# Recurrent mixers: sums and outputs taken out of the scan's turns, native fp32 projections, and attention heads in pairs

### Which function is being tuned?

```
def step(S, inp):
    r_t, w_t, k_t, v_t, a_t, b_t = inp
    sa = einsum('bhvk,bhk->bhv', S, a_t)
    S = S * w_t + sa * b_t + v_t * k_t          # outer products
    return S, einsum('bhvk,bhk->bhv', S, r_t)
```

### What does the change do?

Three things are done. The projections of the recurrent mixers use h and the weights as they are in fp32, eight products a tile. In the scan, the products with v (`U0`) are made in the second level of the inverse; in a turn only the state's part of U is made and added to it, in two banks by the parity of the head; the state is kept for all four chunks, and the outputs of all chunks are made after the last turn. The picks are laid out anew: one in each of the last three levels, one behind each copy or pair of sums. In the attention of the first block two heads make one group: their products with the values alternate between the two halves of the array's columns and leave PSUM in one copy.

```
 def pe_mix2
-                    w = pe_split_next(pe, S2)
-                    pe_split_tile(pe, S2, w, 0, P, T, width < P)
-                    pe_split_tile(pe, S2, w, P, width, T)
+                    w = by_k(stream.next(pe))
+                    pe_tiles(pe, w, KD, [(0, P, T), (P, width, T)], lambda k, n: hT[:, k, 0:n], width < P)
...
                 if lev == 1:
+                    pe.wait_ge(freed["A"][tokens % 4], pe.frees(tokens))
+                    for tt in range(2):
+                        j = pe.take("A")
+                        pe.wait_ge(freed["A"][j % 4], pe.opens(j))
+                        for h in range(HEADS_R):
+                            for o in BLOCKS:
+                                ins = pe.eng.matmul(banks["A"][j % 4][o, 64 * h:64 * h + 64], prod[o, 2 * h + tt, 2, :],
+                                                    tok[o, 4 + tt, 64 * h:64 * h + 64], start=True, stop=True)
+                        ins.then_inc(full["A"][j % 4], 1)
                     pe.wait_ge(v_pe, pe.next(v_pe))
...
             for ci in range(T // RC):
+                tt, o = ci // 2, BLOCKS[ci % 2]
+                if ci:
+                    two_u = [pe.take("V") for _ in range(2)]
+                    for j in two_u:
+                        pe.wait_ge(freed["V"][j % 4], pe.opens(j))
+                    pe.wait_ge(v_pe, pe.next(v_pe))
+                    for h in range(HEADS_R):
+                        j = two_u[h % 2]
+                        ins = pe.eng.matmul(banks["V"][j % 4][o, duo(h)], AR[half(h), h // 2, ci, 0, :], S[half(h), ci, duo(h)],
+                                            start=True, stop=True)
+                        if h >= HEADS_R - 2:
+                            ins.then_inc(full["V"][j % 4], 1)
+                j = pe.take("V")
+                pe.wait_ge(freed["V"][j % 4], pe.opens(j))
+                if ci < T // RC - 1:
+                    grow = pe.take("V")
+                    pe.wait_ge(freed["V"][grow % 4], pe.opens(grow))
+                    for h in range(HEADS_R):
+                        pe.eng.matmul(banks["V"][grow % 4][half(h), duo(h)], tok[o, 2 + tt, col(h)], tok[o, 4 + tt, col(h)],
+                                      start=h < 2, stop=False)
+                for i, h in enumerate((0, 2, 4, 1, 3, 5)):
+                    if ci and i in (0, 3):
+                        pe.wait_ge(freed["V"][two_u[h % 2] % 4], pe.frees(two_u[h % 2]))
+                    ins = pe.eng.matmul(banks["V"][j % 4][o, col(h)], XTh[o, 2 * h + tt, :], (U if ci else U0)[o, tt, col(h)],
+                                        start=True, stop=True)
+                ins.then_inc(full["V"][j % 4], 1)
+                pe.wait_ge(freed["V"][j % 4], pe.frees(j))
+                if ci < T // RC - 1:
+                    for h in range(HEADS_R):
+                        ins = pe.eng.matmul(banks["V"][grow % 4][half(h), duo(h)], tok[o, tt, col(h)], SA[o, tt, col(h)],
+                                            start=False, stop=h >= HEADS_R - 2)
+                    ins.then_inc(full["V"][grow % 4], 1)
+            chunks = [pe.take("A") for _ in range(T // RC)]
...
+            for tt in range(2):
+                for h in range(0, HEADS_R, 2):
+                    for part, lhs in ((1, SA[:, tt]), (3, tok[:, 4 + tt])):
+                        for b, o in enumerate(BLOCKS):
+                            for hh in (h, h + 1):
+                                ins = pe.eng.matmul(banks["A"][chunks[2 * tt + b] % 4][half(hh), duo(hh)], lhs[o, col(hh)],
+                                                    prod[o, 2 * hh + tt, part, :], start=h == 0 and part == 1,
+                                                    stop=tt + b == 0 and h == HEADS_R - 2 and part == 3)
...
+            for ci in range(1, T // RC):
+                j = chunks[ci]
                 for h in range(HEADS_R):
+                    ins = pe.eng.matmul(banks["A"][j % 4][half(h), duo(h)], S[half(h), ci, duo(h)], AR[half(h), h // 2, ci, 1, :],
+                                        start=False, stop=h >= HEADS_R - 2)
                 ins.then_inc(full["A"][j % 4], 1)
 def vec_mix2, the turns
+                if lev >= 3:
+                    picks = vec_pick(v, picks, 1)
...
+                    for odd in range(2):
...
+                        E.tensor_tensor(U[o, tt, :].rearrange(by_head, e=64)[:, heads, :],
+                                        banks["V"][j % 4][o, 0:192].rearrange(by_head, e=64),
+                                        U0[o, tt, :].rearrange(by_head, e=64)[:, heads, :], ALU.add).then_inc(freed["V"][j % 4], 1)
...
+                    picks = vec_pick(v, picks, 1)
...
+                E.tensor_copy(SA[o, tt, :], banks["V"][j % 4][o, 0:384]).then_inc(freed["V"][j % 4], 1)
+                v.wait_ge(freed["V"][j % 4], v.frees(j))
+                picks = vec_pick(v, picks, 1)
 def pe_att
-                    for c, val in enumerate(gs[g]["vals"]):
-                        ins = pe.eng.matmul(bank[r, 0:n], val, W["pT"][:, g % 2, c, 0:n], start=c == 0,
-                                            stop=c == len(gs[g]["vals"]) - 1)
+                    last = len(gs[g]["heads"][0][1]) - 1
+                    for c in range(last + 1):
+                        for i, (r, vals) in enumerate(gs[g]["heads"]):
+                            ins = pe.eng.matmul(bank[r, 0:T], vals[c], W["pT"][:, g % 2, c, T * i:T * i + T], start=c == 0,
+                                                stop=c == last)
 the streams of the engines
-                act_norm(act, T, None, SPLIT2[l])
+                act_norm(act, T, None)
-                vec_norm(v, T, None, f"nm_{l}", SPLIT2[l])
+                vec_norm(v, T, None, f"nm_{l}")
-                pool_rest(g, SPLIT2[l], 14)
```

More of the change, by code:

```diff
@@ L897, in pe_att @@
                     bank = banks["A"][jo % 4]
-                    n = P * len(gs[g]["units"])
-                    r = gs[g]["rows"]
-                    for c, val in enumerate(gs[g]["vals"]):
-                        ins = pe.eng.matmul(bank[r, 0:n], val, W["pT"][:, g % 2, c, 0:n], start=c == 0,
-                                            stop=c == len(gs[g]["vals"]) - 1)
+                    last = len(gs[g]["heads"][0][1]) - 1
[3 more added lines that the diff above has]
+                                                stop=c == last)
                     ins.then_inc(full["A"][jo % 4], 1)
@@ L953, in act_att @@
                     act.wait_ge(full["A"][j % 4], act.fills(j))
-                    act.eng.activation(gs[g]["dst"], banks["A"][j % 4][gs[g]["rows"], 0:P * len(gs[g]["units"])],
+                    act.eng.activation(gs[g]["dst"], banks["A"][j % 4][:, 0:T],
                                        ACT.Copy).then_inc(freed["A"][j % 4], 1)
@@ L1033, in build @@
         W0["pn"], e1 = room(e1, DEEP, TC)
-        W0["pT"], e1 = room(e1, 2, 4 * T)
+        W0["pT"], e1 = room(e1, 2, 4 * TC)
         W0["pT"] = W0["pT"].rearrange("p g (c q) -> p g c q", c=4)
@@ L1054, in att0 @@
                 kts = range(4) if side == 0 else range(2, 4)
[L1055 to L1065, removed]
+                for t in range(4):
+                    r = slice(64 * (t // 2), 64 * (t // 2) + 64)
+                    units, heads = [], []
+                    for h in (2 * t, 2 * t + 1):
+                        for qt in range(2):
+                            q0 = T * side + P * qt
+                            units.append({"maps": [[(fm0[r, AQ + h % 4, q0:q0 + P], fm0[r, AK, k0:k0 + nk])]], "nk": nk,
+                                          "scale": 0.125, "sink": par("sink", h),
+                                          "mask": cat["amask"][:, qt * T:(qt + 1) * T] if side == 0 else None})
+                        heads.append((slice(64 * (h % 2), 64 * (h % 2) + 64), [vt0[:, kt, r] for kt in kts]))
+                    gs.append({"units": units, "heads": heads, "dst": yT[:, t, T * side:T * side + T]})
                 for h in range(4):
@@ L1072, in att0 @@
                         units.append({"maps": maps, "nk": nk, "scale": 0.125, "sink": None, "mask": None})
-                    gs.append({"units": units, "rows": slice(0, P), "dst": yT[:, 4 + h, T * side:T * side + T],
-                               "vals": [vt0[:, kt, 128 + 128 * h:256 + 128 * h] for kt in kts]})
+                    gs.append({"units": units, "dst": yT[:, 4 + h, T * side:T * side + T],
+                               "heads": [(slice(0, P), [vt0[:, kt, 128 + 128 * h:256 + 128 * h] for kt in kts])]})
             return gs
@@ L1082, in build @@
         vt1, f0 = room(f0, 4, 512)
-        bias1, _ = room(16000, 16, T)
+        bias1, _ = room(18176, 16, T)
         sq1, f1_ = room(f0, 2, 3 * TC)
@@ L1091, in build @@
         W1["pn"], g0 = room(g0, DEEP, TC)
-        W1["pT"], g0 = room(g0, 2, 4 * T)
+        W1["pT"], g0 = room(g0, 2, 4 * TC)
         W1["pT"] = W1["pT"].rearrange("p g (c q) -> p g c q", c=4)
         W1["st"], g0 = room(g0, DEEP, 8)
```

(138 more changed lines are left out.)

### Where does the old version spend its time?

One profiled execution on the slowest core, in us unless ns is written; L12 is line 12 of the kernel. 1 busy time (PEld: TensorE's weight loads), 2 busy tenths in 40 slices (PEclk: granted clock), 3 DMA queues, 4 the chain that ended last, 5 costly groups with the idle time before them and its releaser, 6 DMA issues.

```text
span 3677.6 us, 52012 instructions
## 1 busy us (share of the span) xinstructions
PE 3346.3 (91%) x21112; PEld 2756.8 (75%) x21112; DVE 1709.1 (46%) x2245; ACT 1296.1 (35%) x1878; POOL 196.3 (5%) x53
## 2 busy tenths in 40 slices
PE   5999989998999899999999999988689999786898
PEld 3787757554888688876537999977579999775698
DVE  2232358663333433333544555537645555375454
ACT  3222243553222322223234444443234443431343
POOL 0000022000000000000000000043000000430000
PEclk8999989999999999999989999989699999885999
DMA  6433411562222122212203444531025455210253
GB/s 269 172 126 137 173 57 68 186 227 80 93 101 91 69 103 92 101 71 103 80 1 137 177 158 173 182 115 59 1 104 183 149 183 181 106 59 1 93 182 115
DMA packets 60544, 437.30 MB, mean 119 GB/s; under 512 B 6608, under 2 KB 7888, under 8 KB 8016
## 3 DMA queue, kind: packets, MB, share of 16 engines
q1 hardware_dynamic: 59216, 424.70, 31.8%
q10 hardware_dynamic: 864, 5.80, 0.4%
q0 software_dynamic: 288, 4.29, 0.3%
HBM read 433.72 MB, written 1.05 MB: 118 GB/s over the span
## 4 chain that ended last, share of the span: by engine, by line
PE 82%; DVE 11%; ACT 4%; issue 1%; DMA 1%; POOL 0%; DVEq 0%; ACTq 0%; SPq 0%
PE bankV L522 27%; PE bankA L522 27%; PE bankA L455 7%; PE bankA L369 5%; PE bankV L455 4%; PE bankV L878 3%; PE bankA L901 2%; DVE arena L789 2%; PE bankA L890 1%; ACT arena L317 1%; DVE arena L417 1%; PE bankV L1558 1%; DVE arena L425 1%; DMA ring<-in_stream 1%; DVE arena L793 1%
## 5 line engine op out<-in xcount | busy, mean ns | idle before, releaser
L400 DVE TENSOR_TENSOR w_lo<-ring,w_hi 128x2048 fp32r<-128x2048 f32 x264 | 605.2, 2292 | 879.0 <-ACT w_hi L394 872.9
L394 ACT ACTIVATE w_hi<-ring 128x2048 fp32r<-128x2048 f32 x264 | 503.9, 1909 | 502.0 <-PE bankA L522 416.1
L522 PE MATMUL bankA<-h_hi,w_lo 128*128 128x256 f32 (+2 forms) x1408 | 472.7, 336 | 54.4 <-DVE h_lo L434 54.3
L522 PE MATMUL bankA<-h_lo,w_hi 128*128 128x256 f32 (+2 forms) x1408 | 463.1, 329 | 0.0
L522 PE MATMUL bankA<-h_hi,w_hi 128*128 128x256 f32 (+2 forms) x1408 | 462.9, 329 | 0.0
L522 PE MATMUL bankV<-h_hi,w_lo 128*128 128x256 f32 (+2 forms) x1408 | 456.1, 324 | 0.8 <-DVE w_lo L400 0.8
L522 PE MATMUL bankV<-h_hi,w_hi 128*128 128x256 f32 (+2 forms) x1408 | 454.3, 323 | 0.0
L522 PE MATMUL bankV<-h_lo,w_hi 128*128 128x256 f32 (+2 forms) x1408 | 454.3, 323 | 0.0
L522 PEld LDWEIGHTS bankA<-h_hi,w_lo 128*128 128x128 f32 (+1 forms) x1408 | 273.1, 194 | 99.6 <-issue 53.6
L522 PEld LDWEIGHTS bankA<-h_hi,w_hi 128*128 128x128 f32 (+1 forms) x1408 | 274.4, 195 | 21.4
L522 PEld LDWEIGHTS bankA<-h_lo,w_hi 128*128 128x128 f32 (+1 forms) x1408 | 274.9, 195 | 19.4
(11 more groups left out here) (271 smaller groups left out, 5176.1 us busy)
## 6 DMA issues: line engine op xcount, KB each, us to landing
ring<-in_stream SPq DMA_DIRECT2D x404, 1024.0 KB, 4.8
shared<-in_tab POOLq DMA_DIRECT2D x1, 2144.0 KB, 11.3
xT<-in_xT ACTq DMA_DIRECT2D x1, 2048.0 KB, 21.5
arena<-in_bias POOLq DMA_DIRECT2D x1, 2048.0 KB, 8.3
pk<-in_pack ACTq DMA_DIRECT2D x1, 1617.0 KB, 8.1
shared<-in_tab ACTq DMA_DIRECT2D x1, 1280.0 KB, 23.9
out<-hT SPq DMA_DIRECT2D x1, 1024.0 KB, 4.5
const<-in_const ACTq DMA_DIRECT2D x1, 449.0 KB, 11.3
```

Of the source, the lines that this page charges most:

```text
L394: act.eng.activation(w_hi[:, sp % 2, :], ring[:, c % WEIGHT_SLOTS, :], ACT.Copy).then_inc(hi_made, 1)
L400: v.eng.tensor_tensor(w_lo[:, sp % 2, :], ring[:, c % WEIGHT_SLOTS, :], w_hi[:, sp % 2, :].bitcast(F32), ALU.subtract).then_inc(used[c % W ...
L522: ins = pe.eng.matmul(out, l[wc], r, start=start and q == 0, stop=stop and q == 2)
```

### How fast was the old version?

| what | value |
|---|---|
| time before, median of three runs | 3687.42 us (3680.09 to 3687.55) |
| the profiled execution's own time | 3679.37 us |
| its span | 3677.6 us |
| TensorE busy | 3346.3 us, 91% |
| VectorE busy | 1709.1 us, 46% |
| ScalarE busy | 1296.1 us, 35% |
| GpSimd busy | 196.3 us, 5% |
| TensorE's share of the chain that ended last | 82% |
| VectorE's share of that chain | 11% |
| mean granted TensorE clock | 0.939 |

### What happened to the run time?

Faster: a run takes 1.5% less time than it did.

The time went from 3684.31 us to 3630.95 us (medians of four runs each, 3680.09 to 3687.55 and 3620.49 to 3632.85): a ratio of 0.985, interval 0.9838 to 0.9861, some 53 us less. That lies in the predicted range, 17 us above the predicted time. The profiled execution has a span of 3628.3 us against 3677.6 us.

What follows compares the result with a forecast made beforehand. TensorE bounds the attention, a TensorE-VectorE chain the scan; in the projections TensorE and the making of split operands take turns. Projections 18, scan 34 and attention 20 sum to 72 us off 3687; predicted 3614 us, range 3580 to 3645.

Steps and rivals of the forecast that it cites:

- The scan: Scan of the recurrent mixers: four turns of some 42 us become 24 us, 17 us less a mixer, 34 us.
- the first turn: First turn of a recurrent mixer's scan: estimated at 3 us, as the last, against 6 us for a middle turn.
- the outputs behind the turns: Output products moved behind the turns of a recurrent mixer's scan: estimated at 6 us.
- The projections: Projections of the two recurrent mixers: native products, about 13% longer but without split parts, save 9 us a mixer, 18 us.
- The attention: Attention of the first two mixers: paired heads' value products fall from 53 to about 27 us; 20 us counted.
- The forecast's way to a slower time: Recurrent mixers' projections: native products after idle stretches run at twice their time, adding some 50 us a mixer; slower 0.03.

### Why was the prediction right in its direction and wrong in one term?

**The main cause.** The time fell by 53 us mostly because the scan's turns became shorter. The scan's part alone, put on the kernel before, took 3653.69 us against 3687.08 us (ratio 0.9906, interval 0.9889 to 0.9922), about 34 us. A middle turn of the scan went from 10.58 to 5.85 us, since the output products and two of its five picks (VectorE's steps that pick the sparse attention's keys) left the chain of TensorE and VectorE. The native projections alone, put on the kernel before, gave 11 us (3671.85 against 3682.95 us, ratio 0.9970). The pairs of heads gave 10.7 us in the first attention mixer and took 7.1 us back in the second, by the two traces; no run has the pairs alone. With 34, 11, 11 and -7 that is 49 us; the few microseconds to the measured 53 are within what single executions differ by.

**The scan: forecast 34 us, right.** It had counted 42 us for four turns and 24 us for what replaces them. The traces show 43.7 to 26.3 us and 44.8 to 26.5 us, some 2 us a mixer given back ahead of it, where the sums of v are now made (1.54 us of products) and three picks now stand, and less than 1 us behind it. By the traces that is 31 us, by the scan's part alone 34 us. Two estimates in it were off: the first turn took 5.0 us, not 3, because two picks, a copy and the scaling of the state lie in it; the outputs behind the turns took 4.3 us, not 6.

**The projections: forecast 18 us, right in kind, somewhat too large.** The step was that native products cost 13% more on TensorE but start earlier and wait for no split parts, so that VectorE can begin some 6 us earlier. The profiled executions show 5.4 and 10.5 us, and the part alone 11 us by the median. What the sum left out is the clock at their start. With the projections alone, in an execution that kept full clock, the first seven chunks took 59.39 us and VectorE began 46.7 us behind the first normalised tile, where the kernel before had taken 53.4 us: 6.7 us earlier. In the profiled execution of the change, which began at half clock, the chunks took 65.63 us and VectorE began after 52.9 us. Also missed: VectorE no longer decides when the next stage begins. Its first steps on the projections ended up inside TensorE's time, and they got shorter, from 16.5 to 7.0 us, with GpSimd's subtractions gone (below).

**The attention: forecast 20 us, measured 3.6 us. This is the step that failed.** It said that two heads' products with the values run side by side on two halves of the array's columns, that 53 us of them become 27, and that most of it counts. Side by side they do run: eight products took 1.94 us in the first attention mixer, where one head's four had taken 1.87 us. In that mixer, whose attention also has the projections of the modulation between its units, the granted clock stayed at 0.98, the products on half the columns went from 24.1 to 12.1 us, and 10.7 us of 179.15 were saved. In the second attention mixer the step took TensorE's clock for given, and there they went from 33.5 to 25.4 us only, while the other products got longer. There the score products read 64 or 32 rows, and only the value products and the transposes read all 128. With a pair they come behind every fourth unit, not every second. The first group came some 10 us later, at a clock of 0.50 until then, and between groups the clock fell back: 0.92 behind a group, 0.50 before the next, with TensorE busy all the time. A score product's two parts took 2.10 us at full clock and 4.00 us at half, and the stretch from the first scores to the output projection grew from 128.46 to 135.57 us.

That it is the clock, and not waits for other engines, shows in the first part of that mixer, up to the values of its sixth head, where TensorE had no gap in any of these profiles:

| second attention mixer, us | to the sixth head's values | the rest | whole |
|---|---|---|---|
| the kernel before | 67.24 | 61.22 | 128.46 |
| the change | 76.37 | 59.20 | 135.57 |
| the change with single heads in that mixer | 67.46 | 62.86 | 130.32 |
| with a pair's heads one after the other | 71.08 | 63.67 | 134.75 |
| with one more product ahead of each score product | 78.27 | 61.22 | 139.49 |
| with four more products in a row between two groups | 68.97 | 63.86 | 132.83 |

The first four rows hold the same number of products in that part. With single heads again it is as short as before, and the clock is 0.99 behind the first group; that kernel took 3623.76 us against the change's 3630.95 us (ratios 0.9827, interval 0.9811 to 0.9843, and 0.985, 0.9838 to 0.9861, which overlap a little). With four products in a row between the groups the part is 7.4 us shorter than in the change in spite of some 10 us of added work in it; with one ahead of each score product, 14.3 us of added work at the clock it ran at made it 1.9 us longer. What of a group keeps the clock up, its length or its distance from the next, stays open: with a pair's heads one after the other the part took 71.08 us, between single heads and the change.

The kernels' times alone would mislead here. With one more product ahead of each score product the kernel took 3618.51 us and with four in a row 3618.68 us, 12 us less than the change. But the one profile of the first, of a slower execution (3629.06 us), has this mixer 3.9 us longer than the change, and that of the second 2.7 us shorter. Most of what the second gained in its profile, 9.6 of 12.8 us, lies in the projections of the recurrent mixers, which both kernels have alike and which it ran at a higher clock. Whether the added products had a part in that is not shown.

The Trainium skill, TensorE: Matmul & The Clock Gate, Part 1, has it that "the default state is throttled, and activity releases the throttle" and that the clock has two states. The traces here agree on the two states (0.50 and 1.00). On the release the measurement differs where activity is taken for being busy: TensorE was busy for 37.30 of 37.30 us and stayed at 0.50.

The forecast's way to a slower time, native products at twice their time after idle stretches, is real but small: in the change's profiled execution it cost about 6 us in the first seven chunks of one recurrent mixer and 5 us in those of the other (65.63 and 64.42 us against 59.39 us at full clock), not 50 us a mixer.

### What carries over to other kernels?

Price a TensorE stage at the clock that the trace grants there, and ask what in it holds that clock: here work taken out of a busy TensorE, and gathered at fewer places, lowered it and lengthened the rest. Where a chain hands over between engines in turns, take out of the turn all that doesn't feed the next one; the gain can be read from the turn's length ahead of time. Where the clock at the start of a stage differs between executions, one profile is not the median. Read what an experiment does in the stage that it acts on: two kernels here got 12 us faster by their medians, and their profiles put little or none of it there.

### What was not expected of the hardware?

TensorE at half clock while busy throughout: 37.30 us busy of 37.30 us, at 0.50, in score products on 64 and 32 rows with transposes between them. The clock rose only in the stretch behind the first group of value products, 3.61 us of products on all rows. Added products on all rows did not act alike in all places. Four in a row behind the first score product took 3.78 us; behind them the parts of score products took 1.12 us each instead of 2.07 us, for some 3 us, and then 2.07 us again. One ahead of each score product, eight of them at 1.06 to 1.22 us, left the clock at 0.50 for 43.26 us.

Small VectorE steps are held up beside a GpSimd subtraction. VectorE's first steps on the projections, before, and GpSimd's two subtractions beside them (start, length, engine, line, operation, operands, count):

```profile
2458.14 3.53 DVE L1816 TENSOR_TENSOR arena<-arena 128x2550 f32<-128x2550 f32 x1 [41.57 <-ACT arena L709]
2459.99 10.80 POOL L345 TENSOR_TENSOR mix_w_lo<-ring,mix_w_hi 128x2048 fp32r<-128x2048 f32 x2 [1.00 <-ACT mix_w_hi L333]
2461.59 4.62 DVE L1819 TENSOR_SCALAR arena<-arena 128x10 f32<-128x10 f32 x1
2466.25 8.39 DVE L1825 SCALAR_TENSOR_TENSOR arena<-arena,pk 128x256 f32<-128x256 f32 x10
```

VectorE's same three steps after:

```profile
2455.43 2.82 DVE L1818 TENSOR_TENSOR arena<-arena 128x2550 f32<-128x2550 f32 x1 [49.63 <-ACT arena L709]
2458.16 0.17 DVE L1821 TENSOR_SCALAR arena<-arena 128x10 f32<-128x10 f32 x1
2458.37 4.05 DVE L1827 SCALAR_TENSOR_TENSOR arena<-arena,pk 128x256 f32<-128x256 f32 x10
```

Ten columns took 4.62 us with GpSimd's subtractions running beside them, and 0.17 us without; the three groups together went from 16.5 to 7.0 us. It goes with the projections: with the scan's part of the change alone, which keeps the subtractions, the same step took 4.61 us, and with the projections' part alone 0.17 us. In the trace of the kernel before the step ended at 2466.21 us, 0.04 us behind the end of the first subtraction; of the ten instructions behind it the first took 4.83 us, to just behind the end of the second subtraction, and the others 0.47 us each. The Trainium skill, SBUF — State Buffer, SBUF: two separate sides, says that GpSimd and some instructions of VectorE share a pair of ports as an exclusive lock, held for a whole instruction. These rows agree with it.
